# VectorE's third take-out of keys moved ahead of the scans, and TensorE's sums of squares one block further back, in an eight-core hybrid attention block

### What is the reference?

```python
hn = rmsnorm(h, norm_mix[l])                      # h * rsqrt(mean(h*h) + eps)
proj = hn @ w_in[l]                               # gq, gk, gv, gg, ga, sq, sk, sv, gates
log_alpha = log_sigmoid(ga @ w_alpha2 + b_alpha) / 16     # 4 heads x 128
cum = cumsum(log_alpha, within a chunk of 64)
k_dec = k * exp(-cum);  k_to_end = k * exp(total - cum)
...
h = h + merged @ w_out
h = h + square(relu(rmsnorm(h) @ w_up)) @ w_down
```

### What does the change do?

One constant and two places in VectorE's program. `squares()` stands ahead of k = 5 of head 1's blocks and no longer ahead of k = 4. `k_evict(2)` is issued in `log_decay(2)`, directly behind `t_b`, and no longer in step KT 1; `k_evict(3)` stays in KT 2. `k_evict` waits for `rs_exp` and for the end of step K h before it reads the banks. No instruction is added or taken away.

```diff
-SQUARES_BEFORE = 4
+SQUARES_BEFORE = 5
...
                 v.tensor_scalar(t_b[:], pair(4), cols[:, C_BA + h:C_BA + h + 1], 0.0, ALU.add,
                                 ALU.min).then_inc(z_min, 1)
+                if h == 2:
+                    k_evict(2)
                 dve.wait_ge(z_ln, 2 * h + 2)
                 dve.wait_ge(z_min, h + 1)
...
                 elif name == "KT":
-                    if i in (1, 2):
-                        k_evict(i + 1)
+                    if i == 2:
+                        k_evict(3)
                     dve.wait_ge(kend_hi, i + 1)
```

### What did one profiled run look like?

The page is one execution under the profiler, slowest core; times in us unless marked ns, Lnnn a source line. Parts: engine busy times, 40 slices in busy tenths (PEclk is TensorE's granted clock), DMA queues, the critical chain, the costliest instruction groups (busy, mean ns, idle before and its releaser), DMA issues.

```text
span 341.8 us, 4440 instructions; the slowest of 8 cores (339.8 to 341.8 us)
## 1 busy us (share of the span) xinstructions
PE 335.1 (98%) x1624; PEld 273.5 (80%) x1624; DVE 278.7 (82%) x337; ACT 247.9 (73%) x336; POOL 1.0 (0%) x7
## 2 busy tenths in 40 slices
PE   8999999989999999999999999999999999999996
PEld 7786788868788888889887767787788788888885
DVE  3679979877987575568859976989999989998894
ACT  4979669937974464533969788877889788888880
POOL 0000000000000000000000000000000000000000
PEclk9999999999999999999999999999999999999999
DMA  6989523350999855769379999999999999999701
GB/s 167 340 244 300 166 85 125 123 157 22 286 302 244 275 191 151 189 197 304 146 210 286 328 307 332 335 328 333 305 337 336 336 335 309 312 342 332 258 2 61
DMA packets 23781, 83.21 MB, mean 243 GB/s; under 512 B 2768, under 2 KB 3152, under 8 KB 23760
## 3 DMA queue, kind: packets, MB, share of 16 engines
q1 hardware_dynamic: 22896, 81.47, 74.9%
q10 hardware_dynamic: 864, 1.46, 1.4%
HBM read 82.40 MB, written 0.52 MB: 243 GB/s over the span
## 4 chain that ended last, share of the span: by engine, by line
PE 76%; DVE 12%; ACT 5%; DMA 4%; issue 2%; SPq 0%; DVEq 0%; ACTq 0%
PE ps L1052 23%; PE ps L1054 22%; PE ps L1053 22%; DVE w_lo L767 3%; DMA w_raw<-xt 2%; DVE x_sqs L788 2%; DMA w_raw<-wt 2%; DVE t_e L850 2%; ACT w_hi L524 1%; DVE t_b L840 1%; PE ps L1331 1%; PE ps L1321 1%; PE ps L1354 1%; ACT t_a L588 1%; DVE xg_lo L808 1%
## 5 line engine op out<-in xcount | busy, mean ns | idle before, releaser
L524 ACT ACTIVATE w_hi<-w_raw 128x1024 fp32r<-128x1024 f32 (+1 forms) x63 | 64.8, 1044 | 17.4 <-PE ps L1054 14.8
L767 DVE TENSOR_TENSOR w_lo<-w_raw,w_hi 128x1024 fp32r<-128x1024 f32 (+1 forms) x63 | 73.3, 1206 | 4.5 <-ACT w_hi L524 4.5
L524 ACT ACTIVATE w_hi<-w_more 128x1024 fp32r<-128x1024 f32 x41 | 43.0, 1059 | 7.8 <-PE ps L1054 7.6
L767 DVE TENSOR_TENSOR w_lo<-w_more,w_hi 128x1024 fp32r<-128x1024 f32 x41 | 48.4, 1217 | 0.1
L767 DVE TENSOR_TENSOR w_lo<-w_gt,w_hi 128x1024 fp32r<-128x1024 f32 x32 | 37.9, 1217 | 2.3 <-ACT w_hi L524 2.3
L1052 PE MATMUL ps<-w_hi,xo_hi 128*128 128x512 f32 x96 | 38.5, 401 | 0.0
L524 ACT ACTIVATE w_hi<-w_gt 128x1024 fp32r<-128x1024 f32 x32 | 33.4, 1060 | 6.0 <-PE ps L1054 5.9
L1053 PE MATMUL ps<-w_lo,xo_hi 128*128 128x512 f32 x96 | 37.5, 390 | 0.0
L1054 PE MATMUL ps<-w_hi,xo_lo 128*128 128x512 f32 x96 | 37.4, 390 | 0.0
L1052 PE MATMUL ps<-w_hi,act_h_hi 128*128 128x512 f32 x64 | 25.9, 405 | 0.0
L1052 PE MATMUL ps<-w_hi,act_u_hi 128*128 128x512 f32 (+1 forms) x68 | 25.8, 380 | 0.0
(11 more groups left out here) (232 smaller groups left out, 705.7 us busy)
## 6 DMA issues: line engine op xcount, KB each, us to landing
w_raw<-wt SPq DMA_DIRECT2D x57, 512.0 KB, 6.5
w_more<-wt SPq DMA_DIRECT2D x41, 512.0 KB, 17.8
w_gt<-wt SPq DMA_DIRECT2D x32, 512.0 KB, 15.6
w_gates<-wt SPq DMA_DIRECT2D x9, 512.0 KB, 4.7
w_raw<-xt SPq DMA_DIRECT2D x6, 512.0 KB, 9.5
w_raw<-xh SPq DMA_DIRECT2D x6, 448.0 KB, 6.4
w_gates<-xh SPq DMA_DIRECT2D x2, 448.0 KB, 8.1
w_raw<-wt SPq DMA_DIRECT2D x2, 256.0 KB, 8.2
```

Source lines behind the costliest of these rows:

```text
L524: a.activation(w_hi[:, m % SLOTS, 0:size], raw_piece(n, size), ACT.Copy).then_inc(hi_done, 1)
L767: v.tensor_tensor(w_lo[:, s, 0:size], raw_piece(w_at(m), size), w_hi[:, s, 0:size].bitcast(F32), ALU.subtract).then_inc(lo_done, 1)
```

### What were the times without the change?

| what | value |
| --- | --- |
| median of 3 runs (lowest, highest) | 343.29 us (342.49, 343.33) |
| the profiled execution's own time | 343.61 us |
| its span on the slowest core (core 0) | 341.8 us |
| spans of the eight cores | 341.8, 340.5, 340.0, 340.4, 340.4, 339.8, 340.8, 341.2 us |
| granted TensorE clock | 0.999 to 1.000 on all cores |
| busy on core 0 | PE 335.1 us (98%), DVE 278.7 us (82%), ACT 247.9 us (73%) |

### What did the forecast say?

TensorE, busy nearly all the span at full clock, was taken as the bound. Gains of 1.56 us everywhere and 0.82 us where squares waited made 2.16 us for the slowest core: 343.29 - 2.16 = 341.1 us, range 340.5 to 342.4.

### Faster or slower?

Change in run time: -0.68%.

The changed kernel takes 340.69 us (median of 6 runs, 340.47 to 341.15) beside 343.14 us for the kernel before in the same comparison, a ratio of 0.9932 with the 95% interval 0.9912 to 0.9952, or 2.3 us with bounds of 1.6 and 3.0. A second comparison, further down, gives 0.9956 (0.9933 to 0.9980), or 1.5 us (0.7 to 2.3). The two intervals overlap from 1.6 to 2.3 us. I had forecast 2.16 us and 341.1 us.

A forecast was written before the change was run, and what follows sets the result against it.

The forecast's parts named there:

- The take-out for TensorE: Ahead of KA 3: with the third head's keys taken out early, TensorE's lost 1.56 us go entirely, nothing late next.
- The hold on VectorE: Third head's scans wait behind the take-out and start 1.38 us later; from L922 on VectorE is 0.25 us late.
- VectorE's room: Ahead of the fourth `t_b`: of 2.90 us idle time on VectorE, 1.09 us stay after the change.
- Rival B: VectorE has less room before the fourth `t_b`; nearest price a further take-out, 1.13 us; twice that gives 342.3 us; chance 0.06.
- rival D: Hold blocks VectorE beyond its cover, slower if the take-out starts at 68.2 or later; example 343.9 us; chance 0.03.
- The squares: Sums of squares, head 1: one block later removes core 0's 0.82 us wait; cores without the wait gain and lose nothing.
- The sum: Core 0 gains 1.56 and 0.82 us; core 7 gains 1.56 us and becomes slowest; gain 2.16 us, 341.1 us.
- A: At the sums of squares: the slowest core gains nothing there, only 1.56 us remain, 341.7 us; chance 0.11 together with E.
- C: Second half: the DMA stream of weights sets the end and the time stays 343.3 us; chance 0.06.
- E: Squares still wait where additions end later; up to 0.82 us of core 0's gain missing, 341.7 us; 0.11 together with A.

The follow-up runs named there:

- k = 7: Changed kernel with the sums of squares ahead of k = 7, two blocks further back than k = 5; ratio 0.9954 to the kernel before.
- the fillers: Changed kernel with one or two extra VectorE multiplications between the third take-out and its scans; ratios 0.9946 and 0.9943 to the kernel before.

### Why was the prediction right, and where it was not?

**The take-out for TensorE.** Right in kind: the gap goes entirely, on all cores, and nothing is late next at KA 3. The term was a little small: 1.56 us by the gap, 1.67 us measured (1.55 us up to KA 3 and 0.12 us behind it). The first matmul behind a wait is followed more slowly: the next one of core 0 before starts at 70.67, 0.31 us behind the one at 70.36, where the step is 0.23 us. This goes with the wait and is most of the 0.12 us.

```profile
70.67 0.40 PE L1053 MATMUL ps<-xg_lo,w_hi 128*128 128x512 f32 x1
```

**The hold on VectorE.** I took 65.56 for the moment at which VectorE sees the end of K 2, 0.50 us behind the start of its last matmul; it was 0.50. The lateness from L922 on was put at 0.25 us and was 0.28. ScalarE's exponentials started right behind a split, as before, so the cover there held. Two readings on the way were loose and change nothing: ScalarE waits for the transfer of a split piece once more than I wrote, 0.6 us at 7.7 us, also in the head. And the 0.5 us ahead of KT 3 are the weight load's; the matmuls lose 0.26 us there.

**VectorE's room.** This step failed, to the safe side. I counted only the idle time ahead of the fourth `t_b` (1.09 us forecast, 0.97 measured, the difference being the 0.12 us above). Behind `t_b` lies another 0.9 us (9.25 - 8.37), since Ln is late anyway. Rival B's price and the point from which rival D decides were both too near by that: B costs nothing up to 1.8 us of extra hold, and D needs more than I wrote. Of the strict order on VectorE's queue, for which I named the Trainium skill (PSUM — Partial Sum Buffer, "Engine vs sequencer instructions"), the fourth take-out is the case where it costs: there the cover is about 1 us and the wait 3.11 us.

**The squares.** The mechanism is as I wrote, and its size hangs on the core: 0.82 us on core 0 and 0.18 us on core 3 before, 0.65 and 0.26 us on two cores of the run with the take-out alone, 0.02 us or nothing on the others. A wait here costs some 0.13 us more than its gap, as at KA 3 (sums to KA 3 is 37.07 us on core 0 before, 36.94 where nothing waits), which I had left out. The cover behind it (over 2 us by my count) is borne out by k = 7, where a delay of 2 x 1.365 = 2.73 us beyond k = 5 loses 1.01 us and so 1.72 us of it were still covered. But the first to wait is `rs_columns`, and I had reckoned with Z 0. That the slowest core would keep this gain I could only argue, and no comparison settles it: with the squares alone the mean span fell by 0.07 us, with a standard error of about 0.1.

**The sum.** 2.16 us were forecast. The stages give 1.67 us on every core and up to 0.95 us where the sums waited. The comparisons give 2.3 and 1.5 us, both with the forecast inside their bounds. In the first profiled pair the slowest core went from 341.8 to 339.0 us, 2.8 us, more than any core can gain by the stages (1.67 + 0.95 = 2.62), so at least 0.2 us of it is the draw of the first transfers. The take-out's part of the sum is shown. The squares' part (2.16 - 1.56 = 0.60 us) is not: that the first comparison came out so near the forecast may be luck, as the second gave 1.5 us.

**The rivals.** A (the slowest core gets nothing from the squares): open. B and D: the mechanism exists, but not here, as the fillers and the fourth take-out show. C (the stream of weights): refuted, since KA 3 to the end stays within 0.1 us of what it was with TensorE 1.7 us earlier (271.2 to 271.6 us; it differs by more than the 0.1 us between cores that I had taken from two of them). E (the edit doesn't do what it says): refuted, with no gap at the sums of the changed kernel.

### What carries over to other kernels?

An instruction that only frees a buffer can be pulled ahead of ready work, if the engine would stand idle there anyway: compare the moment when its input is there with the end of that idle time. For the third head the two were 0.25 us apart (65.56 and 65.31) and it paid; for the fourth they were over 2 us apart and the same edit made the kernel slower than it had been. When the gain is of the size of the scatter between executions, measure stages between two marks on one core: 0.1 us was plain there, while the times could not tell 0.5 us. Then see whether the gain reaches the end, by the mean span of all cores over many executions: here it told about 0.2 us.

### What I had not expected of the hardware

A gap of TensorE cost more than its length. In the second run with the fourth take-out moved, the cores 0 to 5 all stood still for the same 2.4 us ahead of KT 3. On cores 1, 3 and 5 the clock stayed at its full level, and KT 3 to the end was as ever (254.0 to 254.2 us from the first matmul behind it). On cores 0, 2 and 4 the granted clock fell around the end of the gap. Windows of core 2 and then of core 3, with the columns us, PE, PEld, DVE, ACT, POOL busy, granted clock, DMA share, GB/s:

```profile
83.00:86.00 3.00, 0.77 (x7) 0.69 (x7) 3.00 (x6) 3.00 (x8) 0.00 (x0) 1.00 0.58 174
86.00:90.00 4.00, 4.00 (x13) 3.15 (x12) 4.00 (x5) 2.91 (x4) 0.00 (x0) 0.57 1.02 301
90.00:94.00 4.00, 4.00 (x19) 3.32 (x18) 3.13 (x3) 2.92 (x4) 0.00 (x0) 1.00 1.04 323
```

```profile
83.00:86.00 3.00, 0.77 (x5) 0.35 (x4) 3.00 (x6) 3.00 (x8) 0.00 (x0) 1.00 0.22 50
86.00:90.00 4.00, 4.00 (x23) 3.37 (x22) 4.00 (x5) 3.68 (x5) 0.00 (x0) 1.00 0.98 239
90.00:94.00 4.00, 4.00 (x19) 3.34 (x18) 3.56 (x4) 3.63 (x5) 0.00 (x0) 1.00 1.02 310
```

A mean of 0.57 over 4 us means that the clock stood at its half level (1.2 GHz) for most of this stretch, and at 2.4 GHz for the rest. Core 2's matmuls stand 0.43 us apart there (86.71, 87.14) and core 3's 0.23. From the first matmul behind KT 3 to the end core 2 took 341.7 - 86.05 = 255.65 us, 1.6 us more than core 3 (340.5 - 86.47 = 254.03). This is about what is missing above: 1.6 / 343 is 0.0047, and 1.0018 + 0.0047 = 1.0065, beside 1.0051 measured (1.0034 to 1.0067).

It is no accident of one execution. In the five executions behind that ratio, 25 of 40 cores have a mean clock of 0.994 or 0.995, four or more in each execution, and their spans average 342.3 us, against 340.8 us for the other 15. So the slowest core was each time one that had lost its clock. The kernel before, in the same comparison, has none such among 88 cores. In the profile of the first run with this edit the clock fell in the same place on three of the four cores that can be read there (cores 2, 6 and 7, with a mean of 0.57, 0.59 and 0.65 from 86 to 90 us, and not core 3). The Trainium skill, TensorE: Matmul & The Clock Gate, "What's actually happening", names these two levels and says that the clock is set by how busy TensorE has been recently. The trace agrees: the clock fell at a gap. It adds that cores with the same gap can fare differently, and why is not shown. The gaps of 1.6 us ahead of KA 3 and of up to 1.8 us ahead of the sums (squares at k = 3) left the clock at 1.00 in the windows around them, in the profiled executions.
